# Local and memory attention in head pairs beside the projections, with the second output projection in two parts

## The diff under test

- Local attention has 8 units instead of 16: one unit handles both key/value heads of a pair. Their scores alternate between rows 0 to 63 and 64 to 127 of the array and go to separate banks; their value products alternate between the column halves of one bank. Memory attention goes in pairs in the same way, in both layers.
- The strips are reordered: keys and values of the first pair, its queries, then keys and values of the second pair and its queries. Unit u starts beside strip n = 103+u (u below 4) or 108+u-4: its scores come after the first input tile of strip n, its transposes ahead of strip n+1 and after the first tile of strip n+1, its value products after the sixth tile of strip n+1 (after the last one of a short strip).
- The second layer's output projection is divided: 8 strips of five input tiles (the two of memory attention and the three of the first head pair), beside which the second pair's attention runs, and then 8 strips of the three remaining tiles. Each strip is added to x by VectorE. Square, high part and low part are made after the second.
- Score and probability buffers become one (the exponential is written over its input), the sink column is copied by GpSimd, and strips 100 to 112 and 114 use bank 0, strips 113 and 115 bank 4, where neighbours had banks 0 and 1 in turn.

```diff
-N_KV = 98
-N_Q = 102
+N_KV0 = 98
+N_Q0 = 100
+N_KV1 = 103
+N_Q1 = 105
 N_OUT1 = 108
-N_FFN1 = 116
-N_DOWN1 = 160
-N_SECOND = 176
-N_GATE = 186
-N_RET = 187
-N_ZN = 203
-N_MA = 207
-N_ZR = 223
-N_MB = 231
-N_FIN = 247
-N_END = 255
+N_OUT2 = 116
+N_FFN1 = 124
+N_DOWN1 = 168
...
+FIRST_TILES = [6, 7, 0, 1, 2]
+LATE_TILES = [3, 4, 5]
...
     def sw_unit(u):
-        hp, b, s = u // 8, u % 8 // 2, u % 2
+        hp, b = u // TB, u % TB
         keys = 256 if b else P
-        return hp, b, s, keys, (b - 1) * P if b else 0
-
-    NSW = 16
-
-    def sw_bank(u):
-
-        return 1 - u // 2 % 2
-
-
-    MEM_STEPS = {0: {N_CONV + 1: 0, N_CONV + 4: 1, N_CONV + 7: 2, N_CONV + 10: 3},
-                 1: {N_Q - 1: 0, N_Q: 1, N_Q + 1: 2, N_Q + 2: 3}}
-    SW_FIRST = N_Q + 3
-
+        return hp, b, keys, (b - 1) * P if b else 0
+
+    NSW = 8
+
+
+    MEM_AT = ({N_CONV + 1: 0, N_CONV + 5: 1}, {N_QM1 + 3: 0, N_QM1 + 5: 1})
+    SW_AT = {N_KV1 + u if u < TB else N_OUT1 + u - TB: u for u in range(NSW)}
+    mem_out_bank = (2, 1)
+
+    def late_width(n):
+
+        return len(FIRST_TILES) * P if N_OUT1 <= n < N_OUT2 else len(LATE_TILES) * P if N_OUT2 <= n < N_FFN1 else KT * P
...
-        return n % 2 if n < N_OUT1 else (1, 4)[n % 2]
+        return n % 2 if n < N_OUT2 else (1, 4)[n % 2]
 
     def bank_of(n):
 
@@ -472,9 +479,11 @@
             return 0 if n < RT_FIRST + 6 else n % 2
         if n < N_CONV:
             return n % 6
-        if n in (N_KV, N_KV + 1):
-            return 2 + n - N_KV
-        return 0 if n == N_OUT1 - 1 else n % 2
+        if n < N_QM1:
+            return n % 2
+        if n < N_QM1 + 4:
+            return (0, 1, 6, 1)[n - N_QM1]
+        return 4 if n >= N_OUT1 + 5 and n % 2 else 0
...
+            def sw_maxima(u, s):
+
+                hp, b, keys, _ = sw_unit(u)
                 h = 2 * hp + s
-                lg = ps[:, 2 + 2 * (u % 2):4 + 2 * (u % 2), :].rearrange("p k (g m) -> p (k g) m", g=2)
+                lg = ps[:, 2 + 2 * s:4 + 2 * s, :].rearrange("p k (g m) -> p (k g) m", g=2)
+                e = e_sw[:, u % 2, s]
                 dve.wait_ge(sw_scores, u + 1)
                 if u >= 2:
-                    dve.wait_ge(sw_exp, GROUP * (u - 1))
+                    dve.wait_ge(sw_turned, 2 * u - 2)
+                elif u:
+                    dve.wait_ge(mem_pv, 4)
                 else:
                     dve.wait_ge(mem_turned, 16)
                 if u == 0:
                     dve.wait_ge(bias_in, 16)
-                dve.tensor_tensor(s_sw[:, u % 2, :, 1:1 + keys], lg[:, 0:GROUP, 0:keys],
+                dve.tensor_tensor(e[:, :, 1:1 + keys], lg[:, 0:GROUP, 0:keys],
                                   bias[:, GROUP * h:GROUP * h + GROUP, 256 - keys:256], ALU.add)\
                     .then_inc(sw_biased, 1)
-                dve.wait_ge(sw_biased, u + 1)
+                dve.wait_ge(sw_biased, 2 * u + s + 1)
                 dve.wait_ge(sw_sink, u + 1)
-                dve.tensor_reduce(nmx[:, u % 2, 0:GROUP], s_sw[:, u % 2, :, 0:1 + keys], AX.X, ALU.max,
-                                  negate=True).then_inc(sw_max, 1)
-
-            def sw_normalise(u):
-                keys = sw_unit(u)[3]
-                dve.wait_ge(sw_exp, GROUP * (u + 1))
-                dve.reciprocal(den[:, u % 2, 0:GROUP], den[:, u % 2, 0:GROUP]).then_inc(sw_den, 1)
-                dve.wait_ge(sw_den, u + 1)
+                dve.tensor_reduce(nmx[:, s, 0:GROUP], e[:, :, 0:1 + keys], AX.X, ALU.max, negate=True)\
+                    .then_inc(sw_max, 1)
+
+            def sw_normalise(u, s):
+                keys = sw_unit(u)[2]
+                dve.wait_ge(sw_exp, GROUP * (2 * u + s + 1))
+                dve.reciprocal(den[:, s, 0:GROUP], den[:, s, 0:GROUP]).then_inc(sw_den, 1)
+                dve.wait_ge(sw_den, 2 * u + s + 1)
                 some = GROUP - 1
-                dve.tensor_tensor(p_sw[:, u % 2, 0:some, 1:1 + keys], p_sw[:, u % 2, 0:some, 1:1 + keys],
-                                  den[:, u % 2, 0:some].unsqueeze(2).to_broadcast([P, some, keys]),
-                                  ALU.mult).then_inc(sw_probs, 1)
+                e = e_sw[:, u % 2, s, 0:some, 1:1 + keys]
+                dve.tensor_tensor(e, e, den[:, s, 0:some].unsqueeze(2).to_broadcast([P, some, keys]), ALU.mult)\
+                    .then_inc(sw_probs, 1)
...
-                    if n > N_KV + 2:
+                bank = bank_of(n)
+                if n < N_KV0:
+                    scaled(n, bank, qm1[:, n - N_QM1, :], SCALE)
+                elif n in (N_KV0, N_KV1):
+                    scaled(n, bank, kT[:, int(n == N_KV1), :])
+                elif n in (N_KV0 + 1, N_KV1 + 1):
+                    if n > N_KV1:
                         dve.wait_ge(v_turned, 1)
-                    scaled(n, bank_of(n), vT[:])
+                    scaled(n, bank, vT[:])
+                elif n < N_OUT1:
+                    scaled(n, bank, qT[:, n - N_Q0 if n < N_KV1 else GROUP + n - N_Q1, :], SCALE)
                 else:
-                    scaled(n, bank_of(n), qT[:, n - N_Q, :], SCALE)
-
-            for n in range(N_QM1, N_OUT1 + 1):
+                    residual(n - N_OUT1, n, bank)
+
+            for n in range(N_QM1, N_OUT2 + 1):
                 if n == N_QM1 + 2:
                     diagonal(V_MIX1)
                     split(n + 1, KT * P)
@@ -1339,23 +1352,33 @@
                     l1_epilogue(N_QM1)
                 if n >= N_QM1 + 2:
                     l1_epilogue(n - 1)
-                if n > N_QM1 and n != N_QM1 + 2:
-                    split(n + 1, KT * P)
-                if n == N_QM1 + 1:
-                    variance(V_MIX1, EPS_A)
-                if n in (N_KV + 4, N_KV + 5):
-                    t = n - N_KV - 4
+                if n in (N_Q0 + 2, N_OUT1):
+                    t = int(n == N_OUT1)
                     dve.wait_ge(v_turned, t + 1)
                     dve.tensor_copy(vn[:, :, t * P:(t + 1) * P],
                                     ps[:, 7, :].rearrange("p (b f) -> p b f", b=TB)).then_inc(vn_ready, 1)
-                mem_step(1, n)
-                if SW_FIRST <= n < N_OUT1:
-                    for w in ((0,), (1,), (2, 3))[n - SW_FIRST]:
-                        sw_step(w)
-                if n == N_OUT1:
-                    for w in range(4, NSW + 3):
-                        sw_step(w)
-            out_phase(N_OUT1, G_FFN1, 3 * KT)
+                if n - 1 in MEM_AT[1]:
+                    for r in range(2):
+                        mem_normalise(1, MEM_AT[1][n - 1], r)
+                for half in range(2):
+                    if n - 2 in MEM_AT[1]:
+                        mem_evac(1, MEM_AT[1][n - 2], half)
+                    if n in MEM_AT[1]:
+                        mem_maxima(1, MEM_AT[1][n], half)
+                    if n in SW_AT:
+                        sw_maxima(SW_AT[n], half)
+                if n > N_QM1 and n != N_QM1 + 2:
+                    split(n + 1, late_width(n + 1))
+                if n == N_QM1 + 1:
+                    variance(V_MIX1, EPS_A)
+                if n in SW_AT:
+                    for s in range(2):
+                        sw_normalise(SW_AT[n], s)
+                if n - 2 in MEM_AT[1]:
+                    mem_out(1, MEM_AT[1][n - 2])
+                if n - 1 in SW_AT:
+                    sw_out(SW_AT[n - 1])
+            out_phase(N_OUT2, G_FFN1, 3 * KT)
...
-            def mem_scores_of(layer, i):
-                u, q, mk = 4 * layer + i, (qm0, qm1)[layer], (mk0, mk1)[layer]
-                r, t = HD * (i % 2), i // 2
-                if i:
-                    pe.wait_ge(mem_exp, 4 * u)
+            def mem_scores_of(layer, t):
+                w, q, mk = 2 * layer + t, (qm0, qm1)[layer], (mk0, mk1)[layer]
+                if w:
+                    pe.wait_ge(mem_exp, 8 * w)
+                if layer == 0 and t:
+                    pe.wait_ge(ym_lo_ready, 1)
+                if layer:
+                    pe.wait_ge(lin_read, out_index(N_QM1 + 1) + 1)
+                else:
+                    pe.wait_ge(lin_read, N_CONV)
                 for b in range(TB):
-                    ins = pe.matmul(ps[:, 2 + b // 2, b % 2 * NMEM:(b % 2 + 1) * NMEM],
-                                    q[r:r + HD, t, b * P:(b + 1) * P], mk[r:r + HD, t, :],
-                                    start=True, stop=True)
+                    for r in range(2):
+                        rows = slice(HD * r, HD * r + HD)
+                        ins = pe.matmul(ps[:, 2 + 2 * r + b // 2, b % 2 * NMEM:(b % 2 + 1) * NMEM],
+                                        q[rows, t, b * P:(b + 1) * P], mk[rows, t, :], start=True, stop=True)
                 ins.then_inc(mem_scores, 1)
...
+            def mem_beside(layer, n, at):
+
+                if at == 0 and n in MEM_AT[layer]:
+                    mem_scores_of(layer, MEM_AT[layer][n])
+                if at == 1 and n - 2 in MEM_AT[layer]:
```

(206 more changed lines are left out.)

271 lines of the change are left out of this document (134 added, 137 removed).

## The program it belongs to

```python
def _swa_sinks(q, k_band, v_band, sinks, rel_bias, mask, bucket):
    ...
    logits = jnp.einsum('bnqhgd,bnjhd->bnhgqj', qb, k_band).astype(jnp.float32) * (HEAD_DIM ** -0.5)
    ...
    logits = jnp.where(mask[None, :, None, None], logits + bias, -jnp.inf)
    sink = sinks.astype(jnp.float32).reshape(N_KV_HEADS, GROUP, 1, 1)
    m = jnp.maximum(jnp.max(logits, axis=-1, keepdims=True), sink)
    p = jnp.exp(logits - m)
    denom = jnp.sum(p, axis=-1, keepdims=True) + jnp.exp(sink - m)
    probs = (p / denom).astype(v_band.dtype)
    out = jnp.einsum('bnhgqj,bnjhd->bnqhgd', probs, v_band)

def _mem_attention(q_mem, mem_k, mem_v):
    bsz, s = q_mem.shape[0], q_mem.shape[1]
    logits = jnp.einsum('bshd,bmhd->bhsm', q_mem, mem_k).astype(jnp.float32) * (HEAD_DIM ** -0.5)
    probs = jax.nn.softmax(logits, axis=-1).astype(mem_v.dtype)
    return jnp.einsum('bhsm,bmhd->bshd', probs, mem_v).reshape(bsz, s, MEM_WIDTH)
...
        y_mem = _mem_attention(q_mem.reshape(bsz, s, N_MEM_HEADS, HEAD_DIM), mk, mv)
        x = x + jnp.concatenate([y_tok, y_mem], axis=-1) @ w_out
        h = rmsnorm(x, norm_ffn[i])
        x = x + (jax.nn.silu(h @ w_gate[i]) * (h @ w_up[i])) @ w_down[i]
```

## Where the time went without the edit

| what | value |
|---|---|
| time, median of 3 (lowest to highest) | 1716.87 us (1716.22 to 1719.23) |
| the profiled execution's own time | 1716.41 us |
| its span, first to last instruction | 1714.6 us |
| mean granted TensorE clock | 0.995 of full |
| TensorE busy, whole span | 1666.0 us (97%) |
| VectorE, ScalarE, GpSimd busy | 865.3, 575.1, 157.4 us |
| from 581 to 729 us (the second layer's projections and attention): TensorE, VectorE, ScalarE, GpSimd busy | 141.20, 88.26, 70.21, 20.88 us of 148 |
| the same from 676 to 729 us (attention alone) | 47.98, 35.99, 34.59, 15.46 us of 53 |
| the same from 729 to 772 us (output projection) | 43.00, 22.29, 15.51, 9.08 us of 43 |
| last matmul of strip 107 to first of strip 108 (start times) | 675.65 to 728.54 us |
| one matmul of a strip, from start to start (24 in a strip) | 0.23 us |
| VectorE, one local unit of 256 keys: bias add, maximum, reciprocal, multiply; low part of a pair | 0.953, 0.956, 0.168, 0.693; 0.551 us |
| ScalarE, one exponential of 257 with its row sum (two records, three such in a unit) | 0.499 and 0.189 us |
| VectorE's low part of a weight strip, 128x1024 (mean of the page) | 1.272 us |
| VectorE idle until a_hi in each of the second layer's output strips | 1.31 us |

### One profiled run, no edit

The page is one execution under the profiler, slowest core; times in us unless marked ns, Lnnn a source line. Parts: engine busy times, 40 slices in busy tenths (PEclk is TensorE's granted clock), DMA queues, the critical chain, the costliest instruction groups (busy, mean ns, idle before and its releaser), DMA issues.

```text
span 1714.6 us, 20621 instructions
## 1 busy us (share of the span) xinstructions
PE 1666.0 (97%) x7754; PEld 1322.5 (77%) x7754; DVE 865.3 (50%) x1085; ACT 575.1 (34%) x963; POOL 157.4 (9%) x147
## 2 busy tenths in 40 slices
PE   7999999999999999999999999999999999999995
PEld 6877878888888776588888888887677677778884
DVE  5565544444433455654444443336676655355433
ACT  5322332222322333633222223321355531233231
POOL 3100100000000001320000001123211101000001
PEclk9999999999999999999999999999999999999997
DMA  5322622222332321022222232251111111222221
GB/s 209 123 74 74 152 88 98 98 98 97 114 101 85 117 67 57 1 74 92 94 96 98 98 131 86 90 196 64 62 58 54 38 62 37 97 99 98 93 82 50
DMA packets 43901, 154.36 MB, mean 90 GB/s; under 512 B 5149, under 2 KB 8894, under 8 KB 43326
## 3 DMA queue, kind: packets, MB, share of 16 engines
q1 hardware_dynamic: 39874, 146.39, 25.0%
q10 hardware_dynamic: 3964, 7.11, 1.9%
HBM read 149.03 MB, written 4.45 MB: 90 GB/s over the span
## 4 chain that ended last, share of the span: by engine, by line
PE 78%; issue 16%; DVE 4%; POOL 1%; ACT 1%; DMA 0%; SPq 0%; ACTq 0%; POOLq 0%; DVEq 0%
PE ps L1686 22%; PE ps L1687 22%; PE ps L1688 22%; PE ps L2002 1%; PE ps L2016 1%; PE ps L1873 1%; PE ps L1844 1%; PE ps L2038 1%; PE ps L1715 1%; POOL acc L569 1%; PE ps L1735 1%; PE ps L2062 1%; PE ps L1859 1%; DVE w_lo L1040 1%; DVE windows L1401 1%
## 5 line engine op out<-in xcount | busy, mean ns | idle before, releaser
L1686 PE MATMUL ps<-a_hi,w_hi 128*128 128x512 f32 (+1 forms) x1368 | 544.5, 398 | 13.1 <-DVE a_lo L1045 8.5
L1687 PE MATMUL ps<-a_lo,w_hi 128*128 128x512 f32 (+1 forms) x1368 | 534.1, 390 | 0.0
L1688 PE MATMUL ps<-a_hi,w_lo 128*128 128x512 f32 (+1 forms) x1368 | 534.1, 390 | 0.0
L1040 DVE TENSOR_TENSOR w_lo<-raw,w_hi 128x1024 fp32r<-128x1024 f32 (+1 forms) x254 | 323.0, 1272 | 265.2 <-ACT w_hi L661 260.2
L661 ACT ACTIVATE w_hi<-raw 128x1024 fp32r<-128x1024 f32 (+1 forms) x254 | 272.6, 1073 | 257.5 <-PE ps L1688 257.5
L1686 PEld LDWEIGHTS ps<-a_hi,w_hi 128*128 128x128 f32 (+1 forms) x1368 | 256.9, 188 | 78.8 <-issue 18.0
L1688 PEld LDWEIGHTS ps<-a_hi,w_lo 128*128 128x128 f32 (+1 forms) x1368 | 256.7, 188 | 55.4
L1687 PEld LDWEIGHTS ps<-a_lo,w_hi 128*128 128x128 f32 (+1 forms) x1368 | 257.1, 188 | 53.4 <-issue 1.9
L1066 DVE TENSOR_TENSOR tmp<-ps,rstd 128x512 f32<-128x512 f32 x121 | 83.4, 690 | 161.7 <-PE ps L1688 151.5
L1688 PE MATMUL ps<-g_hi,w_lo 128*128 128x512 f32 x352 | 136.9, 389 | 0.0
L1686 PE MATMUL ps<-g_hi,w_hi 128*128 128x512 f32 x352 | 136.9, 389 | 0.0
(11 more groups left out here) (261 smaller groups left out, 1809.3 us busy)
## 6 DMA issues: line engine op xcount, KB each, us to landing
raw<-w SPq DMA_DIRECT2D x143, 512.0 KB, 3.4
raw<-w8b SPq DMA_DIRECT2D x70, 512.0 KB, 3.5
raw<-w_down SPq DMA_DIRECT2D x32, 704.0 KB, 4.1
w<-cmp_w SPq DMA_DIRECT2D x2, 2048.0 KB, 10.6
rel_scratch<-table ACTq DMA_DIRECT2D x1, 2298.0 KB
raw<-w_nsa_o SPq DMA_DIRECT2D x8, 256.0 KB, 2.6
out<-x SPq DMA_DIRECT2D x8, 256.0 KB, 2.0
bias<-rel_scratch ACTq DMA_DIRECT2D x1, 1536.0 KB, 7.8
```

What stands on the lines that cost most here:

```text
L1040: dve.tensor_tensor(w_lo[:, slot, 0:w], raw[:, raw_slot, 0:w], w_hi[:, slot, 0:w].bitcast(F32), ALU.subtract).then_inc(w_lo_ready, 1)
L1686: pe.matmul(o, wh, hi[:, k0 + k, 0:cols], start=start and at == 0, stop=False)
L1687: pe.matmul(o, wh, lo[:, k0 + k, 0:cols], start=False, stop=False)
L1688: ins = pe.matmul(o, wl, hi[:, k0 + k, 0:cols], start=False, stop=stop and at == kt - 1)
```

## Expected

TensorE was taken to set the time where the change acts; a 39 us gain less 12.5, 8 and 3 is about 15 us off 1716.9, giving 1702 us. Predicted 1703 us, range 1692 to 1717.

## On the chip

Run time stayed within half a per cent, down by 0.28%.

The changed kernel takes 1713.45 us (median of 19 runs, 1710.75 to 1716.74) against 1717.97 us before (19 runs beside them). The ratio is 0.9972, 95% interval 0.9966 to 0.9979: faster, by 0.28% or some 5 us, where about 14 (1703 us) were forecast. The profiled execution took 1711.64 us, its span is 1709.8 us, and its mean granted TensorE clock 0.993 (before 0.995). The 19 runs of the changed kernel differ by the clock too: it was 0.993 or 0.994 in the nine up to 1712.53 us, of which the profiled one is one, and 0.990 to 0.992 in the ten above.

A forecast was written before the change was run, and what follows sets the result against it.

The forecast's parts named there:

- less busy time of the paired matmuls: Local scores save about 8.4 us (1.6 more in short units), values 10.6, memory scores 6.8 and memory values 7.0.
- waits of the old attention gone: Some 5 us of TensorE waits in the lone local attention would be filled by strips.
- second part of the projection, beyond its 72 matmuls: Late output strips: first feed-forward strip starts some 12.5 us later than TensorE alone would allow, at 3.75 us a strip.
- waits beside the short strips of the first part: Beside short first-part output strips, a unit needs VectorE about 10.2 us, TensorE 8.3: 4 x 1.9 = 8 us lost.
- waits for one bank among the projections: Waits for bank 0, counted together with the last unit, cost 3 us or more.
- alternating halves would make each matmul take about half the time: Local attention: score records from 0.260 to 0.144 or 0.130 us, value records from 0.384 to about 0.195 us.
- the late part would be paced by VectorE at 3.75 us a strip: Late output strips: 9 matmuls take 2.07 us, but VectorE's addition to low part 3.27 us plus about 0.48 weight split.
- a local unit beside a short strip would take VectorE about 10.2 us: Short first-part strips: bias adds and maxima 3.8 us, normalisings 1.7, the rest waiting for scores and exponentials; TensorE needs 8.3.
- memory attention's saving in both layers would reach the end: Memory attention, both layers: 64 score records save 6.8 us and 32 value records 7.0 us, counted in the 39 us gain.
- transposes stay as they are: Attention transposes are taken as unchanged by the pairing, with no cost put on them.

## Afterwards

### Why the prediction was half right, and what took the gain

The main cause of the measured outcome: pairing heads in opposite halves of the array saved 37 us of TensorE time, and nearly all of it was given back, some 28 us of it to waits for VectorE's in-order program. The largest taker was the second part of the divided output projection. With each tile's low part made there after the next tile's addition, and ScalarE's order changed to match, the kernel fell from 1713.45 to 1700.95 us; with the first layer's copies of transposed probabilities moved ahead as well, to 1694.06 us. With the halves kept apart it rose to 1749.17 us.

That largest taker was forecast, at 12.5 us. The gain was 5 us and not 15 because of what the forecast put at nothing, 15.8 us together: waits of the first layer's transposes (6.5), the lower clock (3.3) and strip matmuls that came further apart once strips were cut into pieces (6). Matmuls and waits that came out 5 us better than forecast hid a third of it, which was luck.

The account, by the traces of before and after (us):

| item | predicted | measured |
|---|---|---|
| less busy time of the paired matmuls | -34.4 | -37.4 (75.2 to 37.8) |
| waits of the old attention gone | -5 | -5.7 (2.7, 2.2 in local, 0.8 in memory attention) |
| second part of the projection, beyond its 72 matmuls | +12.5 | +13.2 (28.7 less 16.4, and 0.8 ahead of it) |
| waits beside the short strips of the first part | +8 | +7.6 |
| waits for one bank among the projections | +3 | +1.5 |
| first layer: transposes waiting for VectorE | none | +6.5 (5.0 for copies, 1.5 for probabilities) |
| lower clock in two places | none | +3.3 (1.6 and 1.7) |
| the rest, by difference: strip matmuls further apart, in strips cut into pieces | none | +6 |
| sum | -16, given as about 15 | -5 |

Point by point:

- **That alternating halves would make each matmul take about half the time: right.** Busy time of local value products fell from 21.5 to 10.8 us and of scores from 18.7 to 9.4. The forecast had read this from the second block's attention, 0.144 and 0.130 us a record. The Trainium skill, "TensorE: Matmul & The Clock Gate", Part 3 (Packing small matmuls), says that matmuls in different parts of the array can run at once; the traces agree. Kept three full matmuls apart, the halves ran one at a time and the time was 1749.17 us. With only the order inside a group undone, value products stayed at 10.8 us and a group of local scores took 2.0 us instead of 1.5 (3.0 alone), so strict alternation isn't needed for some overlap.
- **That the late part would be paced by VectorE at 3.75 us a strip: right.** It was 3.65 us from start to start: 0.67 for the addition, 1.31 idle for ScalarE's square and high part, 1.20 for the low part, 0.47 for the weights. Filling the idle time, in VectorE's order and ScalarE's, brought the strip to 2.17 us and the kernel down by 12.5 us. That experiment had been expected to give 6 to 9 us; in its trace the low part is also shorter (below) and the clock no longer falls.
- **That a local unit beside a short strip would take VectorE about 10.2 us: right.** Three such strips started at 699.81, 709.81 and 719.81 us, 10.0 us apart.
- **That memory attention's saving in both layers would reach the end: wrong, and this is the largest single miss.** The first layer saved 7.7 us of matmuls and gained nothing (576.71 against 576.88 us). Pairing put the transposes of two heads into one pair of banks within one strip; the second set waits for the copy of the first, and that copy stood in VectorE's program behind a convolution epilogue and a weight split. The timeline of the changed kernel:

```profile
90.20 1.06 PE L1757 MATMUL ps<-ident,pm 128*128 128x128 f32 x8 [0.74 <-DVE pm L1108]
...
93.42 0.69 DVE L1175 TENSOR_TENSOR y_lo<-y_s,y_hi 128x512 fp32r<-128x512 f32 x1 [0.70 <-ACT y_hi L765]
...
94.37 1.23 DVE L1055 TENSOR_TENSOR w_lo<-raw,w_hi 128x1024 fp32r<-128x1024 f32 x1 [0.25 <-ACT w_hi L680]
95.51 0.68 DVE L1116 COPY pmT<-ps 128x512 f32<-128x512 f32 x1
96.34 1.06 PE L1757 MATMUL ps<-ident,pm 128*128 128x128 f32 x8 [3.68 <-DVE pmT L1116]
```

The first set was transposed at about 91.3 us and VectorE copied it at 95.51. With only these copies moved ahead the kernel took 1708.63 us. The step that failed is "transposes stay as they are": it counted their length, which held (8.5 and 8.4 us in memory attention), and not what they wait for, 6.5 us where nothing was put.
- **The clock was left out.** It stood at full speed through both stages before. In the profiled execution after the change it fell to half behind the 3.7 us wait and behind six strips, with TensorE idle for 1.3 to 1.9 us ahead of each strip: 12 matmuls took 4.58 us where the later, equal place took 3.02, and a strip 7.34 where 5.60 is usual, 3.3 us in all. "TensorE: Matmul & The Clock Gate" of the Trainium skill, Part 1 (The HAM clock gate), says that idle time makes the array fall back to 1.2 GHz; the trace agrees, with a granted clock of 0.57 from 766 to 770 us. It does not fall each time: in the kernel with the halves apart the same 3.68 us wait left it at 1.00, and in the one with only the first layer's copies moved it fell at 684 and 696 us as well (0.69 and 0.61).
- **Strips cut into pieces were taken as free: wrong by the traces.** In the changed kernel a strip of 24 matmuls in four pieces, with f32 work between them, takes 6.13 us from starts to starts (0.90, 0.80, 2.92 and 1.51), in one piece 5.6. From the first strip of the second layer to the first of its feed-forward part both kernels have the same 480 strip matmuls. From start to start, idle time left out, they take 111.2 us before and 120.6 after, and 118.2 in the kernel with the reordered second part, whose clock stayed at full speed there. TensorE goes over between strip matmuls and other work 20 times before and 82 times after. The transposes take 1.7 us less, so about 6 us are lost, some 0.1 us each time, an estimate. In the first layer the count didn't rise, and nothing is left over there. No run changed only the number of cuts, so that they are the cause is argued and not shown.
- **Whether the division should have been seen as a loss.** The forecast had its costs, 12.5 and 8 us, but compared them only with the old unpaired attention. The undivided form with pairs took 1702.77 us, 11 us less than the divided one: once heads run in pairs, four units alone last only 31 us. Divided and with its second part reordered it is 1700.95 us. The intervals of the two ratios overlap (0.9879 to 0.9916 and 0.9890 to 0.9923), so no gain of the division itself is shown.

### What to carry to other kernels

When small f32 matmuls use half of the array, put the two halves side by side, and read the gain from busy time, not from the length of one. Then, for each stage whose TensorE work shrinks, write down the other engines' round in order, idle steps included: here a strip of 9 matmuls ran no faster than add, wait, subtract and split on VectorE. When work of two heads is gathered into one place, look for the buffer that both now share and where its copy stands in the copying engine's program.

### What the runs showed of the hardware that wasn't expected

VectorE's low part of an operand (128x512, two inputs from SBUF) took 1.27 us in the changed kernel and 0.75 and 0.88 us in two such rows of the kernel in which it is made after the next tile's addition. It goes with where GpSimd's addition falls. In the changed kernel that addition ran from 751.71 us for 1.29 us, and the low part that started at 752.28 ended 0.5 us after it:

```profile
751.71 1.29 POOL L584 TENSOR_TENSOR acc<-acc,sq 128x512 f32<-128x512 f32 x1 [2.36 <-ACT sq L689]
...
752.28 1.26 DVE L1060 SCALAR_TENSOR_TENSOR a_lo<-x,gains,a_hi 128x512 fp32r<-128x512 f32 x1 [1.31 <-ACT a_hi L692]
```

In that other kernel the two met for only a part of the time:

```profile
744.45 1.54 POOL L584 TENSOR_TENSOR acc<-acc,sq 128x512 f32<-128x512 f32 x1 [0.69 <-ACT sq L689]
...
745.66 0.88 DVE L1063 SCALAR_TENSOR_TENSOR a_lo<-x,gains,a_hi 128x512 fp32r<-128x512 f32 x1
```

The Trainium skill, "SBUF — State Buffer", section "SBUF: two separate sides", says that GpSimd and a VectorE instruction with two SBUF inputs share a port pair as an exclusive lock, and that the one that comes second is blocked. These rows agree, with low parts that end 0.5 to 0.6 us after GpSimd's addition in both kernels; no run removed the addition to prove it.

Which halves overlap isn't decided by direct neighbourhood alone. Local value products issued as two matmuls (four records) on one half and then two on the other took 1.45 us for the eight records, as in strict alternation (1.44). Memory scores issued as four matmuls on one half and then four on the other took 2.9 us for 16 records, against 1.9 alternating and 3.9 apart.
